# Differential-attention scores: keys' weights as the moving operand, then a copy, four transposes and the split

## The edit

The product of queries and key weights is turned around. Before, a 128x128 block of weights was held and 64 queries moved, eight times for a half-unit, and the result stood with the model's rows on the partitions. After, the 64 queries of each side are held and 512 columns of weights move, twice for a half-unit, the two sides in the two halves of PE's columns. The result stands with the 2 x 64 queries on the partitions, so ACT copies it to SBUF (`q_out`), PE turns it with four transposes (`q_turn`) into another bank, and the split reads that bank. The turn comes two halves after its product, the head's scores two halves later than before, the steps behind the last head one or two halves later.

```diff
--- before.py
+++ after.py
@@ -118,7 +118,7 @@
 
     def nsa_at(u):
 
-        return KV_END + 3 + 6 * (u // 2) + u % 2
+        return KV_END + 4 + 6 * (u // 2) + u % 2
 
     def put(table, half, step, n=0):
         table.setdefault(half, []).append((step, n))
@@ -151,13 +151,15 @@
                 put(act if kind == "V" else dve, e if kind != "C" else e + 2 + part, "values" if kind == "V" else "turned", (kind, n, part))
         elif kind == "KT":
             for part, half in enumerate(KT_HALVES[n]):
-                put(act, half, "qk_hi", (n, part))
-                put(dve, half, "qk_lo", (n, part))
-            put(pe, e, "d_scores", n)
-            put(dve, e, "d_z", n)
-            put(dve, e, "d_logits", n)
-            put(act, e + 1, "d_exp", n)
-            put(dve, e + 1, "d_scale", n)
+                put(act, half, "q_out", (n, part))
+                put(pe, half + 2, "q_turn", (n, part))
+                put(act, half + 2, "qk_hi", (n, part))
+                put(dve, half + 2, "qk_lo", (n, part))
+            put(pe, e + 2, "d_scores", n)
+            put(dve, e + 2, "d_z", n)
+            put(dve, e + 2, "d_logits", n)
+            put(act, e + 3, "d_exp", n)
+            put(dve, e + 3, "d_scale", n)
         elif kind == "PX":
             put(dve, e + 1, "px", n)
             h = max(e + 4, nsa_at(TILES - 1) + 10)
@@ -178,7 +180,7 @@
         put(dve, LAST["W1", s] + 7, "compressed", s)
 
     for d in range(DH):
-        h = KV_END + (5 if d == DH - 1 else 1 + d)
+        h = KV_END + (7 if d == DH - 1 else 3 + d)
         put(pe, h, "d_fold", d)
         put(act, h + 1, "a_hi", d)
         put(dve, h + 1, "a_lo", d)
@@ -293,6 +295,7 @@
 
 
         own_f = at("own_f", [P, KT, OWN], R_OWN)
+        q_out = [at(f"q_out{n}", [P, COLS], R_OWN + (4 + 2 * n) * KB) for n in range(2)]
         x_own = at("x_own", [P, KT, OWN], R_OWN + 8 * KB)
         q_t = at("q_t", [P, 2 * NH, OWN], R_OWN + 12 * KB)
 
@@ -371,7 +374,8 @@
         gate_done, gate_copied, gate_twice, gates_ready = sem("gate_done"), sem("gate_copied"), sem("gate_twice"), sem("gates_ready")
         brow_done, brow_ready, brow_stored, bias_landed = sem("brow_done"), sem("brow_ready"), sem("brow_stored"), sem("bias_landed")
         d_bias_landed, gain_landed = sem("d_bias_landed"), sem("gain_landed")
-        qk_hi_ready, qk_lo_ready, d_scores_done = sem("qk_hi_ready"), sem("qk_lo_ready"), sem("d_scores_done")
+        q_out_ready, q_turned, qk_hi_ready, qk_lo_ready, d_scores_done = (sem("q_out_ready"), sem("q_turned"), sem("qk_hi_ready"),
+                                                                     sem("qk_lo_ready"), sem("d_scores_done"))
         d_raw_ready, d_z_ready, d_p_exp, d_p_scaled = sem("d_raw_ready"), sem("d_z_ready"), sem("d_p_exp"), sem("d_p_scaled")
         a_done, a_hi_ready, a_lo_ready = sem("a_done"), sem("a_hi_ready"), sem("a_lo_ready")
         px_ready, y_done, y_ready = sem("px_ready"), sem("y_done"), [sem("y_ready0"), sem("y_ready1")]
@@ -515,18 +519,16 @@
 
             def keys_of_heads(b, w, part):
 
-                d = b[1]
-                if d == 0:
-                    if part == 0:
-                        pe.wait_ge(turn_used, TAKEN_NO["Q", 3] + 1)
-                    pe.wait_ge(acc_free[part], len(KV))
+                d, n = b[1], NT * b[1] + part
+                if n == 0:
+                    pe.wait_ge(turn_used, TAKEN_NO["Q", 3] + 1)
+                if n < 2:
+                    pe.wait_ge(acc_free[n], len(KV))
                 else:
-                    pe.wait_ge(qk_lo_ready, NT * (d - 1) + part + 1)
-                for a in range(4):
-                    for side in range(2):
-                        c = (2 * a + side) * P
-                        t = mm(acc[part][:, a * P + side * OWN:a * P + (side + 1) * OWN], w[:, c:c + P],
-                               q_t[:, NH + 2 * d + side, :], start=True, stop=True)
+                    pe.wait_ge(q_out_ready, n - 1)
+                for side in range(2):
+                    t = mm(acc[n % 2][side * OWN:(side + 1) * OWN, :], q_t[:, NH + 2 * d + side, :], w[:, side * COLS:(side + 1) * COLS],
+                           start=True, stop=True)
                 return t
 
             def rows_of_x(b, i, part):
@@ -667,6 +669,19 @@
                                    start=u == 0, stop=u == 1)
                 t.then_inc(kvc_done, 1)
 
+            def q_turn_step(arg):
+
+                n = NT * arg[0] + arg[1]
+                pe.wait_ge(q_out_ready, n + 1)
+                pe.wait_ge(cst_landed, 16)
+                if n < 2:
+                    pe.wait_ge(acc_free[2 + n], len(KV))
+                else:
+                    pe.wait_ge(qk_lo_ready, n - 1)
+                for j in range(4):
+                    t = nc.tensor.transpose(acc[2 + n % 2][:, j * P:(j + 1) * P], q_out[n % 2][:, j * P:(j + 1) * P], ident)
+                t.then_inc(q_turned, 1)
+
             def d_scores_step(d):
 
                 if d == 0:
@@ -773,7 +788,7 @@
 
             steps = {"roots": roots_step, "gates": gates_step, "gates2": gates2_step, "bias": bias_step, "lambda": lambda_step,
                      "turn": turn_step, "compressed": compressed_step, "scores": scores_step, "transposes": transposes_step,
-                     "values": values_step, "d_scores": d_scores_step, "d_fold": d_fold_step,
+                     "values": values_step, "q_turn": q_turn_step, "d_scores": d_scores_step, "d_fold": d_fold_step,
                      "px_turn": px_turn_step, "d_sum": d_sum_step, "ff_sum": ff_sum_step, "end_sum": end_sum_step}
 
             pe.wait_ge(ones_ready, 1)
@@ -886,15 +901,23 @@
                 act.wait_ge(turn_done, OWN_NO["W1", s] + 1)
                 A(hid[:, s, :, :], tw[:, 0:2 * NB].rearrange("p (u n) -> p u n", u=2), ACT.Gelu_apprx_tanh).then_inc(hid_ready, 1)
 
+            def q_out_step(arg):
+                d, part = arg
+                n = NT * d + part
+                act.wait_ge(half_done, KT_HALVES[d][part] + 1)
+                if n >= 2:
+                    act.wait_ge(q_turned, n - 1)
+                A(q_out[n % 2][:, :], acc[n % 2][:, :], ACT.Copy).then_inc(q_out_ready, 1)
+
             def qk_hi_step(arg):
                 d, part = arg
-                if part == 0:
-                    if d == 0:
-                        act.wait_ge(blk_ready, 12)
-                    else:
-                        act.wait_ge(d_scores_done, d)
-                act.wait_ge(half_done, KT_HALVES[d][part] + 1)
-                A(qk_hi[:, tiles4(part), :], acc[part][:, :].rearrange("p (k n) -> p k n", k=4), ACT.Copy).then_inc(qk_hi_ready, 1)
+                n = NT * d + part
+                if n == 0:
+                    act.wait_ge(blk_ready, 12)
+                elif part == 0:
+                    act.wait_ge(d_scores_done, d)
+                act.wait_ge(q_turned, n + 1)
+                A(qk_hi[:, tiles4(part), :], acc[2 + n % 2][:, :].rearrange("p (k n) -> p k n", k=4), ACT.Copy).then_inc(qk_hi_ready, 1)
 
             def d_exp_step(d):
                 c = slice(TILES + d, TILES + d + 1)
@@ -982,7 +1005,7 @@
                 A(end_rstd[:, :], misc[:, 0:OWN], ACT.Sqrt, bias=eps, scale=1.0 / DM).then_inc(end_root, 1)
 
             steps = {"square": square, "rstd": rstd_step, "gates": gates_step, "gates2": gates2_step, "lambda": lambda_step,
-                     "values": natural_step, "evacuate": evacuate_step, "W1": w1_step, "qk_hi": qk_hi_step,
+                     "values": natural_step, "evacuate": evacuate_step, "W1": w1_step, "q_out": q_out_step, "qk_hi": qk_hi_step,
                      "d_exp": d_exp_step, "a_hi": a_hi_step, "y": y_step, "exp": exp_step, "G": g_step,
                      "transposes": transposes_step, "o": o_step, "d_square": d_square_step, "d_rstd": d_rstd_step,
                      "sigmoid": sigmoid_step, "O_square": o_square_step, "ff_rstd": ff_rstd_step, "FA": silu_step,
@@ -1105,7 +1128,7 @@
             def qk_lo_step(arg):
                 d, part = arg
                 v.wait_ge(qk_hi_ready, NT * d + part + 1)
-                V.tensor_tensor(qk_lo[:, tiles4(part), :], acc[part][:, :].rearrange("p (k n) -> p k n", k=4),
+                V.tensor_tensor(qk_lo[:, tiles4(part), :], acc[2 + part % 2][:, :].rearrange("p (k n) -> p k n", k=4),
                                 qk_hi[:, tiles4(part), :].bitcast(F32), ALU.subtract).then_inc(qk_lo_ready, 1)
 
             def d_z_step(d):
@@ -1304,7 +1327,7 @@
         return w.reshape(2, 8, P, DV).transpose(0, 2, 1, 3).reshape(2, P, UNIT)
 
     def heads_turned(w):
-        return w.reshape(2, 8, P, 2, HD).transpose(0, 4, 1, 3, 2).reshape(2, P, UNIT)
+        return w.reshape(2, 2, COLS, 2, HD).transpose(0, 4, 1, 3, 2).reshape(2, P, UNIT)
 
     ff = a["w_ff_in"][0]
     own = {"Q": blocks(join(q_n, q_d)), "G": blocks(g_m), "UN": blocks(a["w_up_nsa"][0]), "UD": blocks(a["w_up_diff"][0]),
```

## The computation

```python
h = rms_norm(x, norm_mix_g)                      # 512 x 2048, float32
proj = h @ w_in
# ... split of proj; q_d and k_d are 512 x 1024 each
q_d = q_d.reshape(B, S, DIFF_HEADS, 2, HD)       # 4 heads, 2 sides, 128
k_d = k_d.reshape(B, S, DIFF_HEADS, 2, HD)
a1 = masked_softmax(einsum('bhqd,bhkd->bhqk', q1b, k1) * scale + bias, mask)
a2 = masked_softmax(einsum('bhqd,bhkd->bhqk', q2b, k2) * scale + bias, mask)
a = a1 - lam * a2                                # then a @ v, per head
# ... gates, up and out projections
x = x + (silu(a) * b) @ w_ff_out                 # 2048 -> 2 x 5632 -> 2048
return rms_norm(x, norm_final_g)
```

## Where the time went without the edit

| what | value |
|---|---|
| time, median of 3 runs | 944.72 us |
| the profiled execution: its own time | 942.09 us |
| the profiled execution: span of the slowest core | 940.1 us |
| PE busy | 783.4 us (83%) |
| PE weight loads (beside PE) | 402.8 us |
| DVE busy, ACT busy | 140.7 us, 148.6 us |
| moved by DMA | 279.38 MB, mean 297 GB/s |
| the chain that ended last | PE 49%, DMA 47% |

### Its profile

How to read it: one execution, slowest core, us unless ns; L and a number is a source line. 1 busy time by engine, 2 the same in 40 slices (tenths; PEclk the granted TensorE clock), 3 DMA queues, 4 the chain that set the end, 5 groups by cost and what they waited for, 6 DMA issues and landing times.

```text
span 940.1 us, 8828 instructions; the slowest of 8 cores (929.8 to 940.1 us)
## 1 busy us (share of the span) xinstructions
PE 783.4 (83%) x3840; PEld 402.8 (43%) x3840; DVE 140.7 (15%) x264; ACT 148.6 (16%) x250; POOL 7.7 (1%) x17
## 2 busy tenths in 40 slices
PE   5999999999999999998877767777766777676766
PEld 4766776777667455554322212222222222221222
DVE  2444232112212232312010200000000000000001
ACT  2372121121111332312100100000000000000000
POOL 1000010000000000000000000000000000000000
PEclk7999999999999999999989999999999999999998
DMA  8996497657677667999999999999999999999993
GB/s 256 335 318 227 178 223 269 262 185 245 208 255 274 229 238 265 314 340 343 342 331 341 343 342 337 341 338 339 338 343 335 337 342 338 336 338 339 346 326 148
DMA packets 39846, 279.38 MB, mean 297 GB/s; under 512 B 4659, under 2 KB 4659, under 8 KB 7168
## 3 DMA queue, kind: packets, MB, share of 16 engines
q1 hardware_dynamic: 38592, 273.76, 85.5%
q0 software_dynamic: 1216, 5.06, 2.0%
HBM read 278.22 MB, written 0.58 MB: 297 GB/s over the span
## 4 chain that ended last, share of the span: by engine, by line
PE 49%; DMA 47%; ACT 1%; DVE 1%; issue 0%; SPq 0%; DVEq 0%
DMA raw<-in_stream 47%; PE ob L566 17%; PE acc L501 13%; PE misc L680 5%; PE acc L528 3%; PE tw L651 3%; PE acc L546 2%; PE ob L513 2%; PE acc L751 1%; PE acc L719 1%; ACT x_nat L838 1%; PE ob L558 1%; PE acc L705 0%; PE acc L692 0%; PE acc L737 0%; DVE sums L1221 0%
## 5 line engine op out<-in xcount | busy, mean ns | idle before, releaser
L566 PE MATMUL ob<-raw,xg 128*64 128x512 f32 x704 | 174.0, 607 | 79.8 <-DMA raw<-in_stream 79.6
L566 PEld LDWEIGHTS ob<-raw,xg 128*64 128x64 f32 x704 | 41.0, 135 | 194.0 <-DMA raw<-in_stream 154.0
L566 PE MATMUL ob<-raw,fu 128*64 128x512 f32 x352 | 87.2, 613 | 37.8 <-DMA raw<-in_stream 37.6
L566 PE MATMUL ob<-raw,own_f 128*64 128x512 f32 x384 | 93.0, 605 | 0.0
L651 PEld LDWEIGHTS tw<-cst,tw_in 128*128 128x128 f32 x424 | 52.6, 194 | 41.2 <-issue 39.6
L566 PEld LDWEIGHTS ob<-raw,fu 128*64 128x64 f32 x352 | 21.2, 137 | 97.8 <-DMA raw<-in_stream 76.0
L651 PE MATMUL tw<-cst,tw_in 128*128 128x64 f32 x424 | 60.2, 285 | 0.7 <-ACT tw_in L883 0.7
L501 PE MATMUL acc<-h_hi,w_lo 128*128 128x512 f32 x128 | 52.2, 408 | 8.4 <-DVE h_lo L1027 8.4
L501 PE MATMUL acc<-h_hi,w_hi 128*128 128x512 f32 x128 | 50.8, 397 | 0.0
L501 PE MATMUL acc<-h_lo,w_hi 128*128 128x512 f32 x128 | 50.8, 397 | 0.0
L827 ACT ACTIVATE w_hi<-raw 128x1024 fp32r<-128x1024 f32 x32 | 33.4, 1053 | 93.9 <-PE acc L501 77.7
(11 more groups left out here) (184 smaller groups left out, 679.7 us busy)
## 6 DMA issues: line engine op xcount, KB each, us to landing
raw<-in_stream SPq DMA_DIRECT2D x248, 1024.0 KB, 16.0
raw<-in_stream SPq DMA_DIRECT2D x8, 512.0 KB, 12.9
x_nat<-in_x_rows SPq DMA_DIRECT2D x2, 2048.0 KB, 38.0
x_t<-in_x_turned SPq DMA_DIRECT2D x3, 1024.0 KB, 21.7
bias<-bias_d POOLq DMA_DIRECT2D x4, 512.0 KB, 21.0
own_nat<-in_own_rows POOLq DMA_DIRECT2D x1, 1024.0 KB, 11.5
gain_row<-in_mix_gain POOLq DMA_DIRECT2D x1, 1024.0 KB, 6.2
x_t<-in_x_turned SPq DMA_DIRECT2D x2, 256.0 KB, 9.9
```

The costliest lines, as they stand in the source:

```text
L566: t = mm(ob[OWN_NO[b] % 2][rows, :], left[:, kt, :], w[:, a * COLS:(a + 1) * COLS], start=kt < 2, stop=kt >= TILES_OF.get(b[0], KT) - 2)
```

## Timing with the edit

Faster: a run takes 0.77% less time than it did.

The changed kernel took 936.15 us (median of four runs), the kernel before beside it 944.12 us (four runs). The ratio is 0.9923, with a 95% interval of 0.9899 to 0.9947: faster by 0.5 to 1.0%. Measured again (seven runs, beside fifteen of the kernel before) it took 940.90 against 946.09 us, ratio 0.9949, interval 0.9927 to 0.9972. The ratios, and every median and mean from the second measurement on, leave out runs in which the cores of one die were clocked lower than the others.

The account below looks back on a forecast made before the run. PE was taken to bound the changed stage, the weight stream only after 417 us. Each half falls from 1.93 to 1.60 us (0.86 + 0.74), 0.33 us x 16 = 5.3 us; 944.7 - 5.3 gives 939.4 us, range 934.5 to 944.5 us.

Parts of the forecast that it names:

- What limits the stage: Stage the change touches: PE is the limit, busy all 26.50 us from 245.90 us, DMA engines only at 0.80.
- The product: Key half-units on PE: two 512-column matmuls replace eight of 64 columns, 1.93 to 0.86 us each, 17.1 us less.
- The extra 1.1 us for changes of form saved: Within the old key products' price: half of one 0.15 us change of form per pair, 1.93 instead of 1.86 us.
- The turn: Four transposes added on PE per key half-unit: 0.74 us each, sixteen times, 11.8 us added.
- The order: Scores two halves later and attention one: said to change only the order, so 0 us.
- The way to the other side: Each turn waits 0.6 us for ACT's copy, sixteen times: 4.3 us slower, 949 us; no chance of its own given.

## Review

### Why the prediction was right, and which terms were off

Some words first. PE takes each 1 MB unit of weights in two half-units; an own half is a half-unit of Q or G, two matmuls of 64 weight columns against 512 moving columns. The form of a step is the number of weight columns that PE holds, 64 or 128. A turn is the four transposes that the change adds for each of 16 half-units of key weights.

**The main cause.** The change is faster because PE is the limit in the stage where it acts and now needs 4.7 us less there: from the first product with key weights to the first product with the values' weights it took 223.7 us before and 219.0 us after, on every one of eight cores. Put one after another, the parts are: the later order alone, put into the kernel before, +1.7 us (225.4 against 223.7 us); the copy and turn on top of it, with the old product, +9.6 us (235.0 against 225.4 us); the new form of the product on top of both -16.0 us (219.0 against 235.0 us), together -4.7 us. How large a part is depends on what else is changed: the new form in the old kernel, without copy and turn, gave -14.9 us. Behind this stretch the weight stream is the limit (DMA share 0.97), and it passed the saving on: in four kernels whose stretch was 14.9 us shorter to 11.3 us longer, the mean of the cores' spans moved by -14.7 to +11.5 us, within 0.2 us of the stretch each time. That is closer than such means are known (from run to run they scatter with a standard deviation of 1.2 us), so one to one is shown to about 1 us.

**What limits the stage** was read rightly from two windows (245.90 to 272.40 us and 312 to 364 us): PE busy without a gap, DMA engines at 0.80 and 0.68. From 364 to 395 us, which the prediction did not look at, they were at 0.95, with PE still full. The reading even held for a saving three times as large. With the new form and no copy or turn, PE did not wait for the stream ahead of the values' products, although the DMA engines were then at 0.99 from 364 to 395 us.

**The product, -17.1 us predicted, -16.0 us measured.** The prediction took a half-unit of keys from 1.93 us, changes of form included, to 0.86 us. Sixteen halves at 0.86 us instead of 1.86 us make -16.0 us: the direction and the unit prices, taken from another matmul of the same form in the same stage, were exact. The extra 1.1 us for changes of form saved did not come in sum. Five of the eight pairs of halves did save one change (the own half behind them fell from 1.01 to 0.86 us), but in the other three a turn of an own result stands between the halves, and there the new form pays changes that the old one did not (1.01 us for the second half), which uses the gain up. The Trainium skill, page "TensorEngine Tiling (Array Packing)", section "When to Use Tiling", names this move: with 64 moving columns, swap the stationary and the streaming operand and tile the columns twofold. The trace agrees that it pays, a pair of halves fell from 3.72 to 1.72 us.

**The turn, +11.8 us predicted, +9.6 us measured.** 0.74 us each was the price of a turn with own halves on both sides. In the schedule two turns stand behind another step of the 128x128 form (0.45 us) and one in four right before the scores, which then save 0.19 us of their own (10.92 against 11.11 us). The mean was 0.60 us. This term was mis-sized by 2.2 us.

**The order, 0 predicted, +1.7 us measured.** This is the step that failed: "The later scores (by two halves) and attention (by one) only change the order", which put the term at nothing. The order sets which forms are neighbours, and so how often PE pays some 0.15 us for the change; with the order alone the first block of x rows came 1.1 us later. The new order also leaves PE two own halves and not three between the turn of x and the second x block, whose split comes behind the copies of that turn; PE waited 0.59 us for it, the only wait of the whole stage. The same page of the Trainium skill says in "Key Properties" that changing the tiling mode, not just the tile, drains TensorE. The trace agrees in so far as each change costs time, and gives a price here: own halves take 0.86 us in a row and 1.01 us behind another form, the scores 10.98 us behind their own form and 11.11 us behind the other. By that rule own halves put between the old key products and the scores cost two changes, which is what the order alone showed: about 0.3 us a head.

**The three errors nearly cancelled**: 1.1 us too much from the product, 2.2 us too much for the turn and 1.7 us missing for the order turn the 5.3 us predicted into the 4.7 us measured on PE's path. That the sum came out near is luck; each of the three terms was off by more than the 0.6 us by which the sum missed.

**The way to the other side** was each turn waiting for its copy, 0.6 us sixteen times, for a kernel 4.3 us slower. It did not happen: PE had no wait for a copy. Two half-units, 1.7 us, lie between the first product of a pair and its turn, and the copy takes 0.6 us and began within 0.2 us of the product's end. Every copy was done at least 1.0 us before its turn.

**The size of the measured gain.** The first comparison (936.15 against 944.12 us) gave 7.3 us by its ratio (5.0 to 9.5 us by its interval), more than the 4.7 us of the path; the second (940.90 against 946.09 us) gave 4.8 us (2.6 to 6.9 us). The time is that of the slowest core. In the profiled execution of the kernel before, the slowest core's span was 5.6 us above the mean of the eight (940.1 against 934.5 us), in that of the changed kernel 3.8 us (934.3 against 930.5 us). So of the 5.8 us between these two spans 1.8 us are how far the slowest core stood above the mean, and the means are 4.0 us apart; in the second comparison this distance was 4.8 us before and 4.2 us after. No mechanism behind the excess was found; that it is scatter is supported by the second comparison, not proved. The predicted 939.4 us was 5.3 us under the 944.7 us it started from and 3.3 us above the 936.15 us measured.

### What to carry to other kernels

A product with few moving columns can be worth turning around even if its result must then be copied and transposed, as long as PE is the limit there, the copy has other work to hide behind, and the streamed form saves more than the turn costs: here 1.00 us against 0.60 us for each half-unit. Price a new matmul by a row of the same form in the same stage, but count the changes of form between neighbours in the new order, not the old, and put steps of one form side by side. To find what a change of a PE-bound stage is worth, measure the stretch between two fixed instructions on every core: here it agreed to 0.1 us between cores, while the slowest core's time scattered by several us.

### What the runs showed of the hardware

- Going between matmuls with 64 and with 128 weight columns costs about 0.15 us of PE time in either direction: an own half 1.01 us against 0.86 us, four transposes 0.59 us against 0.45 us, the scores 11.11 us against 10.98 us.
- The stretch of PE-bound work was the same to 0.1 us on all eight cores and in every profiled execution of the changed kernel (219.0 us), although each core reached its start at another time (186.0 to 192.3 us) and read its weights beside the others.
- Four transposes of 128x128 float32 take 0.44 to 0.45 us behind a step of the same form, although each of their records says 0.27 us: the records overlap, so the price of a group is read from the chain and not from the sum of its records.
